# Gathering the experts' token slots from a high and a low part of the rows, with a weight ring of 15 slots

## The chip, the cores and the metric

## The reference

One model of two parts on 256 tokens of width 1024, all float32. The first part has one mixer (two depthwise convolutions) and one mixture of 32 experts; the second has two layers, each with self-attention in two forms, a cross-attention to 256 memory rows and a mixture of 16 experts. The change touches the three mixtures. Cut to these:

```python
def hierarchical_moe(h, ...):            # first part: 32 experts, two of them per token
    ...
    for e in range(N_EXPERTS):
        act = jax.nn.silu(t @ w1[e]) * (t @ w3[e])
        out = out + combine[:, e:e + 1] * (act @ w2[e])

def expert_choice_moe(h, w_router, w_gate, w_up, w_down):   # second part: 16 experts, 32 tokens each
    affinity = jax.nn.softmax((h @ w_router).astype(jnp.float32), axis=-1)
    gate, idx = lax.top_k(jnp.swapaxes(affinity, 1, 2), cap)
    x_in = jax.vmap(lambda hb, ib: hb[ib])(h, idx)
    a = jnp.einsum('becd,edf->becf', x_in, w_gate)
    u = jnp.einsum('becd,edf->becf', x_in, w_up)
    y = jnp.einsum('becf,efd->becd', jax.nn.silu(a) * u, w_down)
    y = y * gate[..., None].astype(y.dtype)
    return ...  # every y added to its token's row
```

## The kernel before, in words

**Weights.** All weights come through one buffer, `c.ring`, of `RING` (L25) slots of 1 MB (128 partitions x 2048 float32). `weight_stream` (L145) lists the loads in the order of use; there are 438. `sync_load` (L478) issues load n on SP's queue. From load 16 on it waits until the load 16 places earlier has been used up, which TensorE tells by the semaphore `weights_used`, counted up after the last matmul on a slot. SP's queue is in order, so one load that waits holds all behind it. The expert weights of stage 0 are 192 loads, those of stages 1 and 2 are 96 each.

**An expert stage.** I call the three mixtures expert stages 0, 1 and 2. A stage goes through batches of 128 slots: two experts of 64 slots in stage 0 (16 batches), four experts of 32 slots in stages 1 and 2 (4 batches each). First the router: 16 small matmuls (`tensor_route`, L1020, called in `tensor_route_one`, L1048, and `tensor_route_two`, L2188), then softmax and selection on VectorE and ScalarE, beside which TensorE runs matmuls without use on constants (`tensor_warm`, L553). The normed rows lie in `c.xr` (`normed_rows`), tokens on the partitions. For each batch VectorE writes a matrix of zeros and ones, `s.pick` (`vector_build_pick`, L1278), and `tensor_gather` (L1185) multiplies the rows by it: 8 column blocks times 2 token halves, 16 matmuls of 128x128 by 128 columns in float32, into two PSUM banks. `vector_gain` (L1289) takes them out as `s.slots`, times the norm's gain. Then come the gate and the up products, silu and product, a transpose, and the down product, each weight load in two halves (`tensor_halves`, L1195); the pick matrix is transposed (`tensor_pick`, L1226).

**The stage's end.** ScalarE takes a batch's down product out of PSUM as `s.y_high`, in the type float32r, and VectorE takes the remainder as `s.y_low` (L1351, L1308). `tensor_scatter` (L1236) adds both to the tokens' rows with 8 matmuls of 512 columns. Both buffers hold two batches, and ScalarE's write waits for the scatter four steps back.

**The order on TensorE** is written out in `tensor_experts` (L1246): gather of batch 0; then in step q the gate product of q, the scatter of q-2, the gather of q+1, the up product of q, the pick's transpose, the down product of q-1, the transpose of the hidden rows.

Of the kernel before, what the change touches and what calls it, by code (L numbers as in the profile page):

```python
# [8 lines left out]
F32 = mybir.dt.float32  # L9
# [8 lines left out]
P = 128  # L18
# [6 lines left out]
RING = 16  # L25
# [223 lines left out]
def program(nc, a, out, top):  # L249
# [59 lines left out]
    with ExitStack() as s1:  # L309
        route_one_memory(c, s1)  # L310
        tensor_turn_rows(c, ("ffn", 0), c.xr, (0, 1, 2, 3))
        scalar_turned(c, ("ffn", 0), (0, 1, 2, 3))
        vector_norm(c, ("ffn", 0))
        gpsimd_norm(c, ("ffn", 0))
        tensor_route_one(c)
        vector_route_one(c)
        scalar_route_one(c)
        with ExitStack() as s:
            m = experts_memory(c, s, 0, E1, C1, c.r1.pos, c.r1.wts)
            experts_programs(c, m)  # L320
        overflow(c)
    for l in range(1, L2 + 1):
# [18 lines left out]
        with ExitStack() as s:  # L341
            r = route_two_memory(c, s, l)
            tensor_turn_rows(c, ("ffn", l), c.xr, (0, 1, 2, 3))
            scalar_norm(c, ("ffn", l))
            vector_norm(c, ("ffn", l))
            gpsimd_norm(c, ("ffn", l))
            tensor_route_two(c, r)
            scalar_route_two(c, r)
            vector_route_two(c, r)
            m = experts_memory(c, s, l, E2, C2, r.pos, r.aff)  # L350
            experts_programs(c, m)
# [7 lines left out]
def signals(c, sem):  # L359
# [54 lines left out]
    halves = [(m, q, h) for m, q in each for h in range(2)]  # L414
    c.built, c.gathered, c.slots_in = sig("pick_built", each), sig("slots_gathered", halves), sig("slots_gained", halves)
# [731 lines left out]
def experts_memory(c, stack, m, E, C, pos, weight):  # L1147
# [7 lines left out]
    s.pick = sb(f"{tag}_pick", [P, 2, TT, P], stack)  # L1155
# [6 lines left out]
    s.y_high = sb(f"{tag}_out_high", [P, 2, D], stack, F32R)  # L1162
    s.y_low = sb(f"{tag}_out_low", [P, 2, D], stack, F32R)
    return s

# [19 lines left out]
def tensor_gather(c, s, q):  # L1185
    c.pe.wait_ge(*c.built.of(s.m, q))
    for h in range(2):
        for k in range(4 * h, 4 * h + 4):
            o = (k - 4 * h) * P
            for t in range(TT):  # L1190
                last = mm(c, c.psum[:, GATHERED[h], o:o + P], c.xr[:, t, k, :], s.pick[:, q % 2, t], t == 0, t == TT - 1)
        last.then_inc(*c.gathered.next(s.m, q, h))
# [33 lines left out]
def tensor_pick(c, s, q):  # L1226

    for t in range(TT):
        c.pe.transpose(c.psum[:, PICKED, t * P:(t + 1) * P], s.pick[:, q % 2, t], c.ident)
    for t in range(TT):  # L1230
        last = mm(c, c.psum[:, PICKED, T:T + s.per], s.pick[:, q % 2, t], s.weight[:, t, q * s.per:(q + 1) * s.per],
                  t == 0, t == TT - 1)
    last.then_inc(*c.picks.next(s.m, q))

def tensor_scatter(c, s, q):  # L1236
    for t in range(TT):
        pT = s.pickT[:, q % 2, t * P:(t + 1) * P]
        for half in range(2):
            o, cs = c.psum[:, OUT[2 * t + half], :], slice(half * 512, (half + 1) * 512)  # L1240
            mm(c, o, pT, s.y_high[:, q % 2, cs], q == 0, False)
            last = mm(c, o, pT, s.y_low[:, q % 2, cs], False, q == s.n - 1)
# [3 lines left out]
def tensor_experts(c, s):  # L1246
    pe, m, n = c.pe, s.m, s.n
    tensor_gather(c, s, 0)
# [49 lines left out]
def vector_experts(c, s):  # L1298
# [4 lines left out]
    for q in range(n + 2):  # L1303
        if q >= 2:
            for half in range(2):
                cs = slice(half * 512, (half + 1) * 512)
                vec.wait_ge(*c.out_high.of(m, q - 2, half))
                vec.scalar_tensor_tensor(out=s.y_low[:, q % 2, cs], in0=c.psum[:, DOWN[half], :],  # L1308
                                         scalar=s.slot_w[:, q % 2, 0:1], in1=s.y_high[:, q % 2, cs].bitcast(F32),
# [32 lines left out]
def scalar_experts(c, s):  # L1342
    act, m, n = c.act, s.m, s.n
    for q in range(n + 2):
        if q >= 2:
            act.wait_ge(*half_done(c, s, "down", q - 2))
            act.wait_ge(*c.pick_kept.of(m, q - 2))
            if q >= 4:
                act.wait_ge(*c.scattered.of(m, q - 4))
            for half in range(2):  # L1350
                act.activation(s.y_high[:, q % 2, half * 512:(half + 1) * 512], c.psum[:, DOWN[half], :], ACT.Copy,  # L1351
# [909 lines left out]
```

## Time and profile before

| | |
|---|---|
| median of 3 runs | 1609.04 us (1607.77 to 1614.01) |
| the profiled execution | 1613.77 us, of which the span is 1612.5 us |
| PE busy | 1441.6 us (89%), 6808 matmul records |
| weight loads of PE (PEld) busy | 787.5 us (49%) |
| DVE, ACT, POOL busy | 406.0, 219.9, 32.3 us |
| HBM read | 460.49 MB, 286 GB/s over the span |
| gather matmuls | 768 records, 94.9 us busy |
| mean granted clock of TensorE | 0.974 |

A busy share is over the whole span, in which stages with different limits follow each other: DMA moves some 420 GB/s in the three expert stages and far less between them. One float32 matmul of the program shows as two records, each with a weight load of its own (the stationary matrix is what a weight load brings into the array). A merged row gives the start, the length from the first start to the last end, and the number of records.

### The profile page before, as it was taken

What the parts mean: (1) busy time and instruction counts of PE and PEld (TensorE: products, weight loads), DVE (VectorE), ACT (ScalarE), POOL (GpSimd) and SP (SyncE); (2) the same over time, 40 slices, a digit from 0 to 9 for tenths busy, and PEclk for the clock granted to TensorE, in tenths of its full rate; (3) what the DMA queues carried; (4) which work ended last, traced back from release to release, by engine and by line L of the source; (5) the groups of instructions that cost most, each with busy time, mean ns of one, the idle gap of its engine ahead of it and who ended that gap; (6) DMA issues with size and microseconds to landing.
All of it is one profiled execution on the core that took longest, in us unless ns stands there. A gap on an engine that the chain in (4) does not pass through costs nothing. (4 is left out here: it accounts for less than half of the span.)

```text
span 1612.5 us, 16294 instructions
## 1 busy us (share of the span) xinstructions
PE 1441.6 (89%) x6808; PEld 787.5 (49%) x6808; DVE 406.0 (25%) x1044; ACT 219.9 (14%) x486; POOL 32.3 (2%) x81
## 2 busy tenths in 40 slices
PE   6999899999999998798897899877888888998785
PEld 5875645445454543555655633322456565533222
DVE  1871311111112111225522311000245323210002
ACT  2030201010101001214312100000133122000001
POOL 0000000000000000002000000000020000000000
PEclk9999899999999999898999999999999999899998
DMA  8932299999999999952031189999950131499996
GB/s 289 399 132 81 80 411 421 420 420 422 421 421 421 421 421 418 390 200 89 1 104 53 53 363 420 421 421 421 397 210 1 53 105 53 193 421 421 421 421 246
DMA packets 88328, 462.65 MB, mean 287 GB/s; under 512 B 13578, under 2 KB 15804, under 8 KB 38588
## 3 DMA queue, kind: packets, MB, share of 16 engines
q1 hardware_dynamic: 87964, 460.52, 71.5%
q8 instruction: 56, 0.92, 0.2%
q10 hardware_dynamic: 288, 1.05, 0.2%
q14 instruction: 20, 0.16, 0.0%
HBM read 460.49 MB, written 1.05 MB: 286 GB/s over the span
## 5 line engine op out<-in xcount | busy, mean ns | idle before, releaser
L550 PE MATMUL psum<-weight_ring,moe_slots 128*64 128x512 f32 (+1 forms) x2048 | 438.6, 594 | 36.0 <-DMA weight_ring<-w_gate 18.3
L550 PEld LDWEIGHTS psum<-weight_ring,moe_slots 128*64 128x64 f32 (+1 forms) x2048 | 130.9, 123 | 309.3 <-issue 303.9
L550 PE MATMUL psum<-weight_ring,moe_hiddenT 128*64 128x512 f32 (+1 forms) x1024 | 225.7, 595 | 23.1 <-DMA weight_ring<-w_down 21.2
L550 PE MATMUL psum<-weight_ring,columns 128*128 128x512 f32 (+3 forms) x464 | 166.9, 520 | 5.5 <-ACT columns L2030 2.0
L550 PEld LDWEIGHTS psum<-weight_ring,moe_hiddenT 128*64 128x64 f32 (+1 forms) x1024 | 74.7, 123 | 154.5 <-issue 154.3
L550 PE MATMUL psum<-columns,weight_ring 128*128 128x256 f32 x576 | 130.0, 388 | 5.9 <-ACT columns L654 5.9
L550 PEld LDWEIGHTS psum<-weight_ring,columns 128*128 128x128 f32 x464 | 85.1, 192 | 83.5 <-issue 70.4
L550 PEld LDWEIGHTS psum<-columns,weight_ring 128*128 128x128 f32 x576 | 111.8, 195 | 22.9 <-ACT columns L654 7.3
L1351 ACT ACTIVATE moe_out_high<-psum,moe_slot_weight 128x512 fp32r<-128x512 f32 x48 | 30.3, 683 | 555.4 <-PE psum L550 555.4
L1292 DVE TENSOR_TENSOR moe_slots<-psum,width_gains 128x512 f32<-128x512 f32 x48 | 33.2, 691 | 272.3 <-PE psum L550 272.3
L550 PE MATMUL psum<-moe_pick,normed_rows 128*128 128x128 f32 x768 | 94.9, 284 | 4.4 <-DVE moe_pick L1284 4.4
L550 PEld LDWEIGHTS psum<-moe_pick,normed_rows 128*128 128x128 f32 x768 | 93.1, 200 | 11.0 <-issue 5.0
L1308 DVE SCALAR_TENSOR_TENSOR moe_out_low<-psum,moe_slot_weight,moe_out_high 128x512 fp32r<-128x512 f32 x48 | 33.8, 746 | 239.3 <-ACT moe_out_high L1351 239.3
L1318 DVE TENSOR_TENSOR moe_hidden<-moe_gated,psum 128x512 f32<-128x512 f32 x24 | 25.0, 1042 | 262.7 <-PE psum L550 262.7
L550 PE MATMUL psum<-shape_constants 128*128 128x256 f32 x296 | 71.7, 400 | 0.0
L550 PEld LDWEIGHTS psum<-shape_constants 128*128 128x128 f32 x296 | 59.0, 202 | 11.6 <-issue 3.3
L550 PE MATMUL psum<-moe_out_high,moe_pickT 128*128 128x512 f32 x96 | 41.9, 436 | 11.6 <-DVE moe_out_low L1308 11.6
L1361 ACT ACTIVATE moe_gated<-psum 128x512 f32<-128x512 f32 x24 | 14.3, 598 | 259.4 <-PE psum L550 259.4
L870 DVE SCALAR_TENSOR_TENSOR mixed<-u_padded,taps_b,mixed 128x256 f32<-128x256 f32 x120 | 47.6, 476 | 0.0
L550 PE MATMUL psum<-moe_out_low,moe_pickT 128*128 128x512 f32 x96 | 39.1, 408 | 0.0
L634 PE MATMUL psum<-shape_constants,normed_rows 128*128 128x128 f32 x128 | 18.0, 301 | 21.4 <-ACT normed_rows L622 21.4
L580 POOL TENSOR_TENSOR norm_stats<-norm_stats,minus_half 128x2 f32<-128x2 f32 x12 | 8.3, 690 | 1358.2 <-DVE norm_stats L568 1358.2
(257 smaller groups left out, 1015.3 us busy)
## 6 DMA issues: line engine op xcount, KB each, us to landing
weight_ring<-w SPq DMA_DIRECT2D x192, 1024.0 KB, 20.5
weight_ring<-w_gate SPq DMA_DIRECT2D x64, 1024.0 KB, 19.2
weight_ring<-w_up SPq DMA_DIRECT2D x64, 1024.0 KB, 22.3
weight_ring<-w_down SPq DMA_DIRECT2D x64, 1024.0 KB, 26.3
weight_ring<-w_in SPq DMA_DIRECT2D x18, 1024.0 KB, 13.4
weight_ring<-w_mem_kv SPq DMA_DIRECT2D x8, 1024.0 KB, 15.0
weight_ring<-w_o SPq DMA_DIRECT2D x8, 1024.0 KB, 14.8
weight_ring<-w_out SPq DMA_DIRECT2D x4, 1024.0 KB, 14.6
```

The lines of the kernel that those rows point to most:

```text
L550: return c.pe.matmul(o, lhsT, rhs, start=start, stop=stop)
L580: c.pool.tensor_tensor(c.stats[:, 2, :], c.stats[:, 1, :], c.minus_half[:, 0:TT], ALU.pow).then_inc(*c.rstd.next(name))
L634: last = pe.transpose(c.psum[:, b, o:o + P], rows[:, t, k, :], c.ident)
L870: last = vec.scalar_tensor_tensor(out=dst[:, i, :], in0=window, scalar=weight(j, i), in1=dst[:, i, :], op0=ALU.mult, op1=ALU.add)
L1292: c.vec.tensor_tensor(s.slots[:, q % 2, 4 * h:4 * h + 4, :], c.psum[:, GATHERED[h], :].rearrange("p (k s) -> p k s", k=4), c.gains[:, s.ga ...
L1308: vec.scalar_tensor_tensor(out=s.y_low[:, q % 2, cs], in0=c.psum[:, DOWN[half], :], scalar=s.slot_w[:, q % 2, 0:1], in1=s.y_high[:, q % 2, ...
L1318: vec.tensor_tensor(s.hidden[:, :].rearrange("p (j n) -> p n j", j=KF), s.gated[:, :].rearrange("p (n j) -> p n j", j=KF), c.psum[:, UP, : ...
L1351: act.activation(s.y_high[:, q % 2, half * 512:(half + 1) * 512], c.psum[:, DOWN[half], :], ACT.Copy, scale=s.slot_w[:, q % 2, 0:1]).then_ ...
L1361: act.activation(s.gated[:, :], c.psum[:, GATE, :], ACT.Silu).then_inc(*c.silu.next(m, q))
```

## The change

`RING` goes from 16 to 15. Before the router of each stage ScalarE now copies `c.xr` into `s.rows_high` in the type float32r (two copies of 128x1024), and VectorE writes `s.rows_low`, the remainder (two subtractions of 128x1024). `s.pick` becomes float32r. The gather multiplies both parts, so its 16 float32 matmuls become 32 float32r matmuls, and TensorE waits once in a stage for `rows_low`. `s.y_high` and `s.y_low` hold one batch instead of two, and ScalarE's write waits for the scatter three steps back instead of four.

```diff
-RING = 16
+RING = 15
...
-        tensor_route_one(c)
-        vector_route_one(c)
-        scalar_route_one(c)
         with ExitStack() as s:
             m = experts_memory(c, s, 0, E1, C1, c.r1.pos, c.r1.wts)
+            scalar_rows_high(c, m)
+            vector_rows_low(c, m)
+            tensor_route_one(c)
+            vector_route_one(c)
+            scalar_route_one(c)
             experts_programs(c, m)
...
+            m = experts_memory(c, s, l, E2, C2, r.pos, r.aff)
+            scalar_rows_high(c, m)
+            vector_rows_low(c, m)
             tensor_route_two(c, r)
             scalar_route_two(c, r)
             vector_route_two(c, r)
-            m = experts_memory(c, s, l, E2, C2, r.pos, r.aff)
             experts_programs(c, m)
...
-    s.pick = sb(f"{tag}_pick", [P, 2, TT, P], stack)
+    s.pick = sb(f"{tag}_pick", [P, 2, TT, P], stack, F32R)
+    s.rows_high = sb(f"{tag}_rows_high", [P, TT, KD, P], stack, F32R)
+    s.rows_low = sb(f"{tag}_rows_low", [P, TT, KD, P], stack, F32R)
...
-    s.y_high = sb(f"{tag}_out_high", [P, 2, D], stack, F32R)
-    s.y_low = sb(f"{tag}_out_low", [P, 2, D], stack, F32R)
+    s.y_high = sb(f"{tag}_out_high", [P, D], stack, F32R)
+    s.y_low = sb(f"{tag}_out_low", [P, D], stack, F32R)
...
+def vector_rows_low(c, s):
+
+    c.vec.wait_ge(*c.rows_high.of(s.m))
+    for t in range(TT):
+        last = c.vec.tensor_tensor(s.rows_low[:, t], c.xr[:, t], s.rows_high[:, t].bitcast(F32), ALU.subtract)
+    last.then_inc(*c.rows_low.next(s.m))
+
+
+def scalar_rows_high(c, s):
+    c.act.wait_ge(*c.scaled_v.of(("ffn", s.m)))
+    c.act.wait_ge(*c.scaled_a.of(("ffn", s.m)))
+    for t in range(TT):
+        last = c.act.activation(s.rows_high[:, t], c.xr[:, t], ACT.Copy)
+    last.then_inc(*c.rows_high.next(s.m))
...
             for t in range(TT):
-                last = mm(c, c.psum[:, GATHERED[h], o:o + P], c.xr[:, t, k, :], s.pick[:, q % 2, t], t == 0, t == TT - 1)
+                mm(c, c.psum[:, GATHERED[h], o:o + P], s.rows_high[:, t, k, :], s.pick[:, q % 2, t], t == 0, False)
+                last = mm(c, c.psum[:, GATHERED[h], o:o + P], s.rows_low[:, t, k, :], s.pick[:, q % 2, t],
+                          False, t == TT - 1)
...
 def tensor_experts(c, s):
     pe, m, n = c.pe, s.m, s.n
+    pe.wait_ge(*c.rows_low.of(m))
     tensor_gather(c, s, 0)
...
-            if q >= 4:
-                act.wait_ge(*c.scattered.of(m, q - 4))
+            if q >= 3:
+                act.wait_ge(*c.scattered.of(m, q - 3))
```

The other lines of the diff declare the two semaphores, read `s.pick` as float32 where it is transposed, and drop the index `q % 2` from the two output buffers.

On TensorE, the gather of the first batch of stage 0 (`moe_pick` is the matrix of zeros and ones, `normed_rows` the rows) stands before as

```order
22 L550 MATMUL psum<-route_chosen,shape_constants 128x32 x5
23 L550 MATMUL psum<-moe_pick,normed_rows 128x128 x16
24 L550 MATMUL psum<-weight_ring,moe_slots 64x512 x16
```

and of the change as

```order
22 L556 MATMUL psum<-route_chosen,shape_constants 128x32 x5
23 L556 MATMUL psum<-moe_pick,moe_rows_high 128x128
24 L556 MATMUL psum<-moe_pick,moe_rows_low 128x128
25 L556 MATMUL psum<-moe_pick,moe_rows_high 128x128
26 L556 MATMUL psum<-moe_pick,moe_rows_low 128x128
...
54 L556 MATMUL psum<-moe_pick,moe_rows_low 128x128
55 L556 MATMUL psum<-weight_ring,moe_slots 64x512 x16
```

The 16 matmuls in a row became 32 that alternate between the two parts; the place in the order is the same.

On VectorE, ahead of the router of stage 1 (`r_stats` is the router's first step), before

```order
357 L611 TENSOR_SCALAR normed_rows<-residual,norm_stats 128x1024
358 L662 TENSOR_SCALAR columns<-psum,width_gains 128x256 x4
359 L2218 TENSOR_REDUCE r_stats<-psum 128x2
```

and of the change

```order
358 L617 TENSOR_SCALAR normed_rows<-residual,norm_stats 128x1024
359 L668 TENSOR_SCALAR columns<-psum,width_gains 128x256 x4
360 L1179 TENSOR_TENSOR moe_rows_low<-normed_rows,moe_rows_high 128x1024 x2
361 L2245 TENSOR_REDUCE r_stats<-psum 128x2
```

The two subtractions stand between the norm and the router, in VectorE's order.

On SP's queue, from the mixer's weights to the experts' of stage 0, with the waits, before

```order
35 L486 DMA weight_ring<-w_out 128x4x512 x3
36 L486 DMA weight_ring<-w_out 128x4x512 [waits weights_used]
37 L486 DMA weight_ring<-w_mem_kv 128x4x512 [waits weights_used] x2
38 L486 DMA weight_ring<-w 128x2048 [waits weights_used]
39 L486 DMA weight_ring<-w 128x2048 [waits rows_scaled_scalar,rows_scaled_vector]
40 L486 DMA weight_ring<-w 128x2048 [waits weights_used] x190
```

and of the change

```order
35 L492 DMA weight_ring<-w_out 128x4x512 x2
36 L492 DMA weight_ring<-w_out 128x4x512 [waits weights_used] x2
37 L492 DMA weight_ring<-w_mem_kv 128x4x512 [waits weights_used] x2
38 L492 DMA weight_ring<-w 128x2048 [waits rows_scaled_scalar,rows_scaled_vector]
39 L492 DMA weight_ring<-w 128x2048 [waits weights_used] x191
```

The waits begin one load earlier, and every load behind waits for the one that stands 15 places ahead of it.

## Rows read from the trace of the kernel before

**Rows 1.** Windows: us; PE, PEld, DVE, ACT, POOL busy; PEclk, DMA share, GB/s.

```profile
202.00:635.00 433.00, 425.43 (x2210) 201.28 (x2206) 75.04 (x178) 34.67 (x59) 0.00 (x0) 1.00 1.01 420
932.00:1134.00 202.00, 175.22 (x892) 63.06 (x888) 18.14 (x52) 8.24 (x14) 0.00 (x0) 1.00 1.01 419
1391.50:1593.50 202.00, 175.38 (x894) 63.18 (x890) 18.15 (x52) 8.24 (x14) 0.00 (x0) 1.00 1.00 416
```

**Rows 2.** SP's waits ahead of stage 0 and of stage 2: total us, times, longest.

```profile
SPq L486 <- PE psum L550: 32.5, 1, 32.5
...
SPq L486 <- PE psum L550: 37.0, 1, 37.0
```

**Rows 3.** Timeline of PE: waits for the last loads of stages 0, 1, 2.

```profile
635.20 3.68 PE L550 MATMUL psum<-weight_ring,moe_hiddenT 128*64 128x512 f32 x16 [1.28 <-DMA weight_ring<-w]
...
1134.03 3.63 PE L550 MATMUL psum<-weight_ring,moe_hiddenT 128*32 128x512 f32 x16 [1.32 <-DMA weight_ring<-w_down]
...
1593.65 3.63 PE L550 MATMUL psum<-weight_ring,moe_hiddenT 128*32 128x512 f32 x16 [1.30 <-DMA weight_ring<-w_down]
```

**Rows 4.** Chain piece of float32 matmuls (layer 2); timeline of PE in a scatter.

```profile
1339.48 14.02 PE psum L550 x32
...
249.20 0.39 PE L550 MATMUL psum<-moe_out_low,moe_pickT 128*128 128x512 f32 x1
249.44 0.40 PE L550 MATMUL psum<-moe_out_high,moe_pickT 128*128 128x512 f32 x1
```

**Rows 5.** Timeline of PE: first gathers of the stages, routers' matmuls.

```profile
173.26 7.01 PE L550 MATMUL psum<-route_weights,columns 128*128 128x36 f32 x32 [1.06 <-DVE columns L662]
...
191.43 3.84 PE L550 MATMUL psum<-moe_pick,normed_rows 128*128 128x128 f32 x32 [1.19 <-DVE moe_pick L1284]
...
907.11 3.72 PE L550 MATMUL psum<-route_weights,columns 128*128 128x16 f32 x32 [1.06 <-DVE columns L662]
...
921.24 5.47 PE L550 MATMUL psum<-moe_pick,normed_rows 128*128 128x128 f32 x32 [1.58 <-DVE moe_pick L1284]
...
1379.84 6.56 PE L550 MATMUL psum<-moe_pick,normed_rows 128*128 128x128 f32 x32 [1.58 <-DVE moe_pick L1284]
```

**Rows 6.** Windows around the routers and first gathers, columns as in rows 1.

```profile
173.90:180.00 6.10, 6.10 (x30) 6.10 (x30) 0.00 (x0) 0.00 (x0) 0.00 (x0) 0.50 0.00 0
...
911.20:914.40 3.20, 3.20 (x10) 2.35 (x9) 1.37 (x6) 1.51 (x2) 0.00 (x0) 0.50 0.00 0
...
921.50:924.70 3.20, 3.20 (x16) 3.20 (x16) 0.00 (x0) 0.00 (x0) 0.00 (x0) 0.50 0.00 0
924.90:931.10 6.20, 5.42 (x35) 2.69 (x35) 2.55 (x10) 0.00 (x0) 0.00 (x0) 1.00 0.01 3
...
1379.90:1385.50 5.60, 5.60 (x26) 5.60 (x27) 0.69 (x1) 0.00 (x0) 0.00 (x0) 0.50 0.00 0
1385.70:1390.80 5.10, 4.32 (x25) 1.59 (x25) 1.86 (x9) 0.00 (x0) 0.00 (x0) 1.00 0.02 3
```

**Rows 7.** Timelines of DVE and ACT at stage 1's router; lines of 128x1024 operations.

```profile
910.86 0.19 DVE L2218 TENSOR_REDUCE r_stats<-psum 128x2 f32<-128x32 f32 x1 [3.90 <-PE psum L550]
...
911.31 0.23 ACT L2206 ACTIVATE r_affinity<-r_affinity 128x32 f32<-128x32 f32 x1 [4.82 <-DVE r_affinity L2219]
...
L574 ACT ACTIVATE squares<-residual 128x1024 f32<-128x1024 f32 x10 | 10.6, 1059 | 142.8 <-DVE residual L705 88.4 <-DVE residual L2162 33.2 <-DVE residual L1338 13.4
L622 ACT ACTIVATE normed_rows<-residual,norm_stats 128x1024 f32<-128x1024 f32 x8 | 17.2, 2146 | 9.2 <-POOL norm_stats L580 9.2
...
L901 DVE TENSOR_TENSOR mixed<-mixed,layer_mean 128x1024 f32<-128x1024 f32 x1 | 1.2, 1224 | 0.0
```

**Rows 8.** Lines: stage 0's products, ScalarE's output copy; busy, mean ns, idle before.

```profile
L550 PE MATMUL psum<-weight_ring,moe_slots 128*64 128x512 f32 x1024 | 227.7, 595 | 6.2 <-DMA weight_ring<-w 5.3 <-DVE moe_slots L1292 0.8
L550 PE MATMUL psum<-weight_ring,moe_hiddenT 128*64 128x512 f32 x512 | 114.4, 597 | 1.9 <-DMA weight_ring<-w 1.9
L1351 ACT ACTIVATE moe_out_high<-psum,moe_slot_weight 128x512 fp32r<-128x512 f32 x48 | 30.3, 683 | 555.4 <-PE psum L550 555.4
```

More of the change, by code:

```diff
@@ L414, in signals @@
     halves = [(m, q, h) for m, q in each for h in range(2)]
+    c.rows_high = sig("rows_high", [(m,) for m, _ in batches])
+    c.rows_low = sig("rows_low", [(m,) for m, _ in batches])
     c.built, c.gathered, c.slots_in = sig("pick_built", each), sig("slots_gathered", halves), sig("slots_gained", halves)
@@ L1228, in tensor_pick @@
     for t in range(TT):
-        c.pe.transpose(c.psum[:, PICKED, t * P:(t + 1) * P], s.pick[:, q % 2, t], c.ident)
+        c.pe.transpose(c.psum[:, PICKED, t * P:(t + 1) * P], s.pick[:, q % 2, t].bitcast(F32), c.ident)
     for t in range(TT):
-        last = mm(c, c.psum[:, PICKED, T:T + s.per], s.pick[:, q % 2, t], s.weight[:, t, q * s.per:(q + 1) * s.per],
+        last = mm(c, c.psum[:, PICKED, T:T + s.per], s.pick[:, q % 2, t].bitcast(F32), s.weight[:, t, q * s.per:(q + 1) * s.per],
                   t == 0, t == TT - 1)
@@ L1240, in tensor_scatter @@
             o, cs = c.psum[:, OUT[2 * t + half], :], slice(half * 512, (half + 1) * 512)
-            mm(c, o, pT, s.y_high[:, q % 2, cs], q == 0, False)
-            last = mm(c, o, pT, s.y_low[:, q % 2, cs], False, q == s.n - 1)
+            mm(c, o, pT, s.y_high[:, cs], q == 0, False)
+            last = mm(c, o, pT, s.y_low[:, cs], False, q == s.n - 1)
     last.then_inc(*c.scattered.next(s.m, q))
@@ L1307, in vector_experts @@
                 vec.wait_ge(*c.out_high.of(m, q - 2, half))
-                vec.scalar_tensor_tensor(out=s.y_low[:, q % 2, cs], in0=c.psum[:, DOWN[half], :],
-                                         scalar=s.slot_w[:, q % 2, 0:1], in1=s.y_high[:, q % 2, cs].bitcast(F32),
+                vec.scalar_tensor_tensor(out=s.y_low[:, cs], in0=c.psum[:, DOWN[half], :],
+                                         scalar=s.slot_w[:, q % 2, 0:1], in1=s.y_high[:, cs].bitcast(F32),
                                          op0=ALU.mult, op1=ALU.subtract).then_inc(*c.out_low.next(m, q - 2, half))
@@ L1347, in scalar_experts @@
             act.wait_ge(*c.pick_kept.of(m, q - 2))
-            if q >= 4:
-                act.wait_ge(*c.scattered.of(m, q - 4))
+            if q >= 3:
+                act.wait_ge(*c.scattered.of(m, q - 3))
             for half in range(2):
-                act.activation(s.y_high[:, q % 2, half * 512:(half + 1) * 512], c.psum[:, DOWN[half], :], ACT.Copy,
+                act.activation(s.y_high[:, half * 512:(half + 1) * 512], c.psum[:, DOWN[half], :], ACT.Copy,
                                scale=s.slot_w[:, q % 2, 0:1]).then_inc(*c.out_high.next(m, q - 2, half))
```

## The prediction

> **What bounds the kernel now.** I read the windows by stage first, because the busy share of the page is a mean over stages with different limits. In the three expert stages DMA is busy throughout at 416 to 420 GB/s [rows 1], so each stage lasts as long as its bytes need. PE is nearly as busy in stage 0, 425 of 433 us, and has room in stages 1 and 2, 175 of 202 us. Next, the waits of SP's queue: ahead of a stage it sits for 32.5 us (stage 0) to 37.0 us (stage 2) on one wait for PE [rows 2]; stage 1 looks the same. The ring is then full, and no byte moves until PE frees the first slot, at the end of the first half of the first gate product. Last, PE's timeline near the end of each stage: it waits for the last loads, 1.28, 1.32 and 1.30 us each time [rows 3]. So a stage's end is the time of its first freed slot, plus the bytes not yet loaded by then at 420 GB/s, plus a fixed tail. PE's speed inside a stage drops out as long as PE keeps up, and PE's speed ahead of the first freed slot counts in full.
>
> **The ring, 16 to 15 slots.** When the first slot comes free, 15 loads lie there instead of 16. One more load of 1,048,576 bytes has to come behind it at 420 GB/s [rows 1]: 2.5 us in each stage, 7.5 us in all. Between the stages the transfers are far ahead of their use, and nothing there waits longer. This is the surest term; its bounds are 7.4 and 7.6.
>
> **The gather.** The change is meant to be cheaper on PE, so I looked for what sets the gather's pace. A float32 matmul of 512 columns stands as two records at 14.02 / 32 = 0.44 us each, while the scatter's float32r matmuls of 512 columns start 249.44 - 249.20 = 0.24 us apart, one record each [rows 4]. So float32 streams the columns twice in each of two records, and float32r once in one. Before, a batch's gather is 16 matmuls, 32 records: 32 weight loads and 32 double passes of 128 columns. Of the change it is 32 loads and 32 single passes. The columns are halved, the loads are not. The router's matmuls show what loads cost with hardly any columns: 32 records of 16 columns took 3.72 us, against 3.84 us for the gather's 32 of 128 [rows 5]. So it is the loads that pace the gather at the upper clock, and 128 single columns hide under a load as 128 double ones do. At the lower clock it is the same: 7.01 us for 32 records of 36 columns, 6.56 us for a first gather [rows 5, 6]. I take 0 for the gather's own time. Its bounds are the same pace and half of it, since nothing in the rows shows a float32r load by itself without 512 columns to hide it.
>
> At the lower clock 32 loads took 7.01 us, 0.22 us each [rows 5, 6]. The Trainium skill (TensorE: Matmul & The Clock Gate, LDWEIGHTS) gives a load's time as its columns over 1.2, which is 107 ns for 128 whatever the clock. By it a first gather at the lower clock would fall from 6.56 to about 3.4 us and the sum by some 3 us; the row says otherwise, and the row decides.
>
> **The clock at the first gathers.** This is the term that I am least sure of. At stages 1 and 2 the gather of batch 0 begins at the lower level, because PE had little to do during the selection. Before, it comes out of the gather at the upper one: 0.50 in 921.5 to 924.7 and 1.00 from 924.9; 0.50 to 1385.5 and 1.00 from 1385.7 [rows 6]. The router's streams, full of loads and thin in columns, did the opposite: the clock stayed at 0.50 through all of 173.9 to 180.0, and the stream at 907.1 to 910.8 was followed by 0.50 at 911.2 [rows 5, 6]. The new gather carries half of the columns per load. I take it to leave the clock where it was, as the router's streams did. Then stage 1's gather lasts 6.56 us, as stage 2's does now, instead of 5.47 [rows 5]: 1.1 us. And both first gate halves, 16 records at 3.63 us as in the down product [rows 3], begin at the lower level. At worst they take twice as long, 3.6 us more; at best nothing more; I take half, 1.8 us each, since the gate's own columns bring the clock up. The sum is 1.1 + 1.8 + 1.8 = 4.7 us, with bounds 0 and 8.3. In stage 0 the gather runs at the upper level, behind the long filler on constants; I take 0 there.
>
> **High and low parts.** Two copies on ScalarE, about 1.06 us each as the 128x1024 squares, and two subtractions of 1.22 us on VectorE [rows 7]. They stand ahead of the router's steps on both engines, while PE does the router's matmuls. At stage 1 ScalarE is free from 911.31 - 4.82 = 906.49 and VectorE has to be at r_stats at 910.86 [rows 7]. 906.5 + 2.1 + 2.4 = 911.0 or a little over with the handover: 0.3 us late, on the chain that leads to the gather. At stages 0 and 2 the router's matmuls run at the lower clock and last longer (7.01 us at stage 0 [rows 5]), which covers it. If the copies cost what the strided scaling does, 2.146 us [rows 7], it is some 2.5 us at stage 1 and a little at stage 2. I take 0.3, bounds 0 and 3. PE's wait for `rows_low` is over long before the gather (911 against 921).
>
> **One output buffer and PE's place in it.** ScalarE's copy already waits 555.4 us in 24 waits for the down product [rows 8], some 23 us a batch, and the scatter three steps back lies ahead of that product on PE. The new wait is met when it is reached: 0. No transfer is added.
>
> **Sum:** 7.5 + 0 + 4.7 + 0.3 = 12.5 us. The profiled execution took 1613.77 us, 4.7 us above the median of the runs, so it would become 1626.3; against the median, 1609.04 + 12.5 = **1621.5 us**. With the bounds of its terms the case reaches from 1616.4 to 1627.9.
>
> **Rivals.**
>
> *The clock returns as before.* Then only the ring and the 0.3 us are left, 7.8 us, 1616.8 us. For it: the new gather is not as thin as the router's streams.
>
> *The gather gets faster after all: not slower.* If a float32r load costs half of what the float32 loads show, all three first gathers halve: (3.84 + 5.47 + 6.56) / 2 = 7.9 us earlier [rows 5]. Against 7.8 us from ring and subtractions the time is 1608.9 us, no change. It decides once the first gathers save over 7.8 us together, which needs nearly the whole half. Inside the stages the gain is lost, since DMA sets their length [rows 1]. The Trainium skill (FP8 and Floating Point Precision, TensorE Precision Notes) counts four passes for true FP32 and a single truncated one for reduced; on passes alone, two parts would cost half, and this rival would be the forecast. The rows with few columns speak against it.
>
> *The gathers inside stage 0 get slower.* PE's room there is small: it waits for loads 5.3 + 1.9 = 7.2 us in all [rows 8]. With the ring's 2.5 us that makes 9.7 us, over 15 gathers some 0.65 us each; more than that, and PE becomes stage 0's bound. If each gather fell to the lower level, 6.56 instead of 3.84 us [rows 5], that were 2.7 x 15 = 41 us, less 9.7, on top of 12.5: about 1653 us. Against it: the clock of stage 0 is 1.00 in all its waits and scatters [rows 1], and dense products stand on both sides of each gather.
>
> **How the numbers follow.** Chances: forecast 0.58, clock as before 0.26, faster gather 0.10, slower gathers in stage 0 0.06. About 0.5% (8 us) is what a measurement here can tell from no change. The forecast's case is above that but for its low end: 0.54 of 0.58. The second case at 7.8 us lies just below it, so I give 0.10 of its 0.26 to slower and the rest to same. The third is same, with a little for faster. Sums: slower 0.70, same 0.27, faster 0.03. The range takes in the forecast's 1616.4 to 1627.9, the second case at 1616.8 and, since the runs before already spread over 6 us, some 3 us below and 1 above: 1613 to 1629.
>
> **What would show it.** Right: the new gather still takes about 3.7 us a batch at the upper clock; stages 1 and 2 show 0.50 through the first gather and into the gate; SP's first load of a stage is followed by DMA at 420 GB/s for one load more; PE waits for loads more often in stage 0. Wrong: a gather near 2 us a batch, a granted clock at 1.00 as soon as now, or PE without waits in stage 0.

## The result, and the profile after

The change took **1620.32 us**, median of 4 runs (1619.68 to 1621.65), against 1608.4 us (1606.7 to 1614.01) for the kernel before, run beside it: a ratio of 1.0069, with a 95% interval of 1.0043 to 1.0095. In six more runs it took 1620.29 us (1617.45 to 1622.82) against 1609.16, a ratio of 1.007 (1.0053 to 1.0087). So it is slower by some 11 us. The profiled execution took 1621.65 us, with a span of 1620.3 us; the profiled execution of before was long for its kernel, so the two spans lie only 7.8 us apart.

The page of the change, its busy times and its gather's groups (busy us, mean ns of one, idle time before):

```profile
PE 1442.7 (89%) x6808; PEld 785.9 (49%) x6808; DVE 413.2 (26%) x1050; ACT 225.6 (14%) x492; POOL 32.3 (2%) x81
...
L556 PE MATMUL psum<-moe_pick,moe_rows_high 128*128 128x128 f32 x384 | 92.7, 286 | 4.6 <-DVE moe_pick L1311 4.6
...
L556 PE MATMUL psum<-moe_pick,moe_rows_low 128*128 128x128 f32 x384 | 93.0, 287 | 0.0
```

The two groups add up to 185.7 us where the gather had 94.9, but that is a trap: their records alternate, each is still open when the next one starts, and a group's busy time then counts every overlap in both. PE's own total moved from 1441.6 to 1442.7 us. The pace has to be read from the starts. PE's timeline of the change, first gather of stage 0, then the router and first gather of stage 1, the router of stage 2, and the waits for the last loads of the three stages:

```profile
191.70 0.30 PE L556 MATMUL psum<-moe_pick,moe_rows_high 128*128 128x128 f32 x1 [1.28 <-DVE moe_pick L1311]
191.84 0.28 PE L556 MATMUL psum<-moe_pick,moe_rows_low 128*128 128x128 f32 x1
191.95 0.28 PE L556 MATMUL psum<-moe_pick,moe_rows_high 128*128 128x128 f32 x1
...
637.88 3.68 PE L556 MATMUL psum<-weight_ring,moe_hiddenT 128*64 128x512 f32 x16 [1.29 <-DMA weight_ring<-w]
...
907.83 3.72 PE L556 MATMUL psum<-route_weights,columns 128*128 128x16 f32 x32 [1.06 <-DVE columns L668]
...
922.39 0.45 PE L556 MATMUL psum<-moe_pick,moe_rows_high 128*128 128x128 f32 x1 [1.68 <-DVE moe_pick L1311]
922.63 0.42 PE L556 MATMUL psum<-moe_pick,moe_rows_low 128*128 128x128 f32 x1
922.85 0.41 PE L556 MATMUL psum<-moe_pick,moe_rows_high 128*128 128x128 f32 x1
...
929.04 0.41 PE L556 MATMUL psum<-moe_pick,moe_rows_low 128*128 128x128 f32 x1
930.24 14.79 PE L556 MATMUL psum<-weight_ring,moe_slots 128*32 128x512 f32 x64 [0.78 <-DVE moe_slots L1319]
...
1141.79 3.63 PE L556 MATMUL psum<-weight_ring,moe_hiddenT 128*32 128x512 f32 x16 [1.37 <-DMA weight_ring<-w_down]
...
1368.31 3.72 PE L556 MATMUL psum<-route_weights,columns 128*128 128x16 f32 x32 [1.06 <-DVE columns L668]
...
1602.21 3.63 PE L556 MATMUL psum<-weight_ring,moe_hiddenT 128*32 128x512 f32 x16 [1.29 <-DMA weight_ring<-w_down]
```

In stage 0 the matmuls start 0.11 us apart, 32 of them in 3.7 us, as before [rows 5]. In stage 1 they start 0.21 us apart. The rows of the routers and of the waits for the last loads, with those of SP below, cut an execution into sections; for the kernel before the routers are in [rows 5] and the waits in [rows 3]. SP's queue of the change, its first load after the long wait ahead of each stage:

```profile
199.93 0.80 SPq L492 DMA_DIRECT2D weight_ring<-w  x2
...
936.43 0.33 SPq L492 DMA_DIRECT2D weight_ring<-w_up  x1
...
1396.91 0.33 SPq L492 DMA_DIRECT2D weight_ring<-w_up  x1
```

The same of the kernel before:

```profile
199.73 0.80 SPq L486 DMA_DIRECT2D weight_ring<-w  x2
...
931.14 5.99 SPq L486 DMA_DIRECT2D weight_ring<-w_gate  x6
...
1390.84 5.99 SPq L486 DMA_DIRECT2D weight_ring<-w_gate  x6
```

And its router of stage 2, which began at 1363.56 in PE's timeline and took longer than that of stage 1 [rows 5]:

```profile
1363.56 5.57 PE L550 MATMUL psum<-route_weights,columns 128*128 128x16 f32 x32 [1.06 <-DVE columns L662]
```

I call F the time from a router's first matmul to SP's first load, S the time from there to the start of the down half that waits for the stage's last load, and G the stretch from there to the next router. Each number in this table is a difference of two such rows (us; the lower rows are kernels of the next section). In brackets behind G stands the granted clock over that stretch, from windows:

| profiled execution | S0 | G to 1 | F1 | S1 | G to 2 | F2 | S2 | span |
|---|---|---|---|---|---|---|---|---|
| before, 16 slots | 435.5 | 271.9 (0.96) | 24.0 | 202.9 | 229.5 (0.97) | 27.3 | 202.8 | 1612.5 |
| the change | 438.0 | 270.0 (0.97) | 28.6 | 205.4 | 226.5 (0.99) | 28.6 | 205.3 | 1620.3 |
| the change, second profile | 437.8 | 269.4 (0.97) | 29.6 | 205.3 | 226.5 (0.99) | 28.6 | 205.3 | 1618.4 |
| 15 slots alone (second) | 437.5 | 269.6 (0.97) | 24.0 | 205.3 | 231.5 (0.96) | 24.0 | 205.3 | 1611.5 |
| 16 slots with both parts | 435.0 | 272.3 (0.96) | 26.8 | 202.8 | 230.9 (0.96) | 26.5 | 202.7 | 1615.4 |
| the change, 64 columns | 437.6 | 269.5 (0.97) | 26.6 | 205.3 | 229.3 (0.98) | 28.6 | 205.2 | 1619.5 |
| the change, gather undone | 437.7 | 272.2 (0.96) | 24.1 | 205.3 | 231.5 (0.96) | 24.0 | 205.4 | 1619.6 |
| the change with filler | 437.5 | 269.7 (0.96) | 23.0 | 205.3 | 229.3 (0.97) | 23.0 | 205.3 | 1609.0 |
| before with filler | 435.1 | 275.7 (0.94) | 23.0 | 202.9 | 231.5 (0.95) | 23.0 | 202.8 | 1607.8 |
| the change, high part alone | 435.6 | 272.2 (0.96) | 25.2 | 205.2 | 229.9 (0.96) | 23.2 | 205.3 | 1612.2 |
| 17 slots alone | 432.6 | 274.4 (0.94) | 23.7 | 200.3 | 230.0 (0.96) | 23.7 | 200.2 | 1602.5 |

Between before and the change the stages are longer by 2.48, 2.47 and 2.49 us, F1 by 4.57 and F2 by 1.32, and the two G are shorter by 1.96 and 3.01. The rest (the time before the first router, the F of stage 0, the tail) makes -0.6, and the sum is the 7.8 us between the spans.

### The profile page after: what moved, and what is told of

The parts are those of the page before. It is cut to its first block and busy times, and to the rows that moved or that the text cites. A ratio compares the mean times of both kernels' runs of the same rounds, so it can differ in the third digit from the quotient of the medians.

```text
span 1620.3 us, 16312 instructions
## 1 busy us (share of the span) xinstructions
PE 1442.7 (89%) x6808; PEld 785.9 (49%) x6808; DVE 413.2 (26%) x1050; ACT 225.6 (14%) x492; POOL 32.3 (2%) x81
## 5 line engine op out<-in xcount | busy, mean ns | idle before, releaser
L556 PE MATMUL psum<-weight_ring,moe_slots 128*64 128x512 f32 (+1 forms) x2048 | 444.4, 600 | 39.8 <-DMA weight_ring<-w_gate 19.2
L556 PE MATMUL psum<-moe_pick,moe_rows_high 128*128 128x128 f32 x384 | 92.7, 286 | 4.6 <-DVE moe_pick L1311 4.6
L556 PE MATMUL psum<-moe_pick,moe_rows_low 128*128 128x128 f32 x384 | 93.0, 287 | 0.0
L556 PEld LDWEIGHTS psum<-moe_pick,moe_rows_high 128*128 128x128 f32 x384 | 78.0, 203 | 10.5 <-issue 9.8
L556 PEld LDWEIGHTS psum<-moe_pick,moe_rows_low 128*128 128x128 f32 x384 | 78.2, 204 | 0.7
L1388 ACT ACTIVATE moe_gated<-psum 128x512 f32<-128x512 f32 x24 | 14.3, 598 | 273.1 <-PE psum L556 273.1
## 6 DMA issues: line engine op xcount, KB each, us to landing
weight_ring<-w_out SPq DMA_DIRECT2D x4, 1024.0 KB, 14.3
```

Of the source, the lines that this page charges most:

```text
L556: return c.pe.matmul(o, lhsT, rhs, start=start, stop=stop)
L1388: act.activation(s.gated[:, :], c.psum[:, GATE, :], ACT.Silu).then_inc(*c.silu.next(m, q))
```

## The experiments

### The ring

**15 slots alone** (the kernel before with one number changed):

```diff
-RING = 16
+RING = 15
```

> The kernel before with 15 slots in the ring and nothing else changed. Theory A (each slot of the ring is worth one load of 2.5 us at the start of each expert stage): 7.5 us slower than before, between 6 and 9; the granted clock of the first gathers as before. Theory B (the loads are far enough ahead that a slot is worth nothing, and the whole difference comes from the work ahead of the first gate product): no difference, under 2 us.

Measured: 1613.07 us (12 runs) against 1609.5 (34 runs), ratio 1.003 (1.0013 to 1.0047), which is 4.8 us with an interval of 2.1 to 7.6. Once more, beside the change on one chip:

> 15 slots alone once more, on the same chip as the change. By the sections (A) 7.5 us over the kernel before, by the totals so far (B) 3 to 5. First freed slot to last load in the three stages 437.5 to 438, 205.2 and 205.2 us either way.

Measured: 1613.53 us against 1609.16, ratio 1.0026 (1.0012 to 1.0039), 4.2 us, 1.9 to 6.3. The sections of its profile say 2.1, 2.4 and 2.5 us, 7 us over the three stages. The stages lose what was forecast and the medians lose less, both times; the part on the sum shows where the rest may lie.

**17 slots alone.** Room came from holding one batch in `s.y_high` and `s.y_low`, as in the change, and from putting five small buffers of other stages into memory that is idle at that time.

```diff
-RING = 16
+RING = 17
...
-    s.y_high = sb(f"{tag}_out_high", [P, 2, D], stack, F32R)
-    s.y_low = sb(f"{tag}_out_low", [P, 2, D], stack, F32R)
+    s.y_high = sb(f"{tag}_out_high", [P, D], stack, F32R)
+    s.y_low = sb(f"{tag}_out_low", [P, D], stack, F32R)
...
```

> The kernel before with 17 slots: the two output buffers for one batch each, as in the change, and a few buffers of the mixers laid into buffers that are idle then (the convolution's mean and roots into the second memory keys, the attention weights into the columns). No high and low parts. Theory A: 2.5 us less in each expert stage, 7.5 us faster than before as a whole, and the single output buffer costs nothing. Theory B (a slot is worth nothing): no difference.

Measured: 1601.99 us (8 runs) against 1607.9, ratio 0.9958 (0.9943 to 0.9972): 5.9 us between the medians, where I expected 7.5. SP's first load of stage 1, and in PE's timeline the wait for its last one:

```profile
928.80 8.95 SPq L486 DMA_DIRECT2D weight_ring<-w_gate  x7
```

```profile
1129.08 3.63 PE L550 MATMUL psum<-weight_ring,moe_hiddenT 128*32 128x512 f32 x16 [1.35 <-DMA weight_ring<-w_down]
```

200.3 us instead of 202.9; stage 0 gave 2.9 and stage 2 gave 2.6. Inside a stage a slot is worth one load time in both directions; in the medians it is again worth less. This kernel also carries the single output buffer, and shows no cost of it.

### What paces the gather

**64 columns instead of 128**, from the third batch of a stage on:

```diff
+            o, w = (k - 4 * h) * P, P if q < 2 else P // 2
...
+                to, pick = c.psum[:, GATHERED[h], o:o + w], s.pick[:, q % 2, t, 0:w]
+                mm(c, to, s.rows_high[:, t, k, :], pick, t == 0, False)
+                last = mm(c, to, s.rows_low[:, t, k, :], pick,
...
```

> The change, but from batch 2 of a stage on the gather moves only 64 of the 128 columns of the pick matrix and only these are taken out (the other half of the slots keeps older contents, so the result is not the reference's). Weight loads: as many as in the change. Theory A (the loads set the gather's pace): a gather with 64 columns takes as long as one with 128, 3.5 to 3.8 us. Theory D (the single passes set it, and the change already gained from them): about half, near 2 us.

Measured: one run of 1620.91 us. PE's timeline in a steady gather of stage 0:

```profile
420.13 0.28 PE L556 MATMUL psum<-moe_pick,moe_rows_high 128*128 128x64 f32 x1
420.24 0.28 PE L556 MATMUL psum<-moe_pick,moe_rows_low 128*128 128x64 f32 x1
```

Again 0.11 us from start to start, with half of the columns. **The high part alone** halves the matmuls and with them the loads:

```diff
-                mm(c, c.psum[:, GATHERED[h], o:o + P], s.rows_high[:, t, k, :], s.pick[:, q % 2, t], t == 0, False)
-                last = mm(c, c.psum[:, GATHERED[h], o:o + P], s.rows_low[:, t, k, :], s.pick[:, q % 2, t],
-                          False, t == TT - 1)
+                last = mm(c, c.psum[:, GATHERED[h], o:o + P], s.rows_high[:, t, k, :], s.pick[:, q % 2, t],
+                          t == 0, t == TT - 1)
```

> The change with the gather of the high part alone: 16 float32r matmuls a batch instead of 32, so the low part is missing from the slots. If the weight loads pace the gather (A), a gather inside stage 0 takes about 1.8 us instead of 3.6, and the first gathers of stages 1 and 2 about 3.4 instead of 6.8. If the columns or the number of records did not matter, it would stay at 3.6 (B). Inside the stages nothing is gained either way: first freed slot to the last load 437.5, 205.2 and 205.2 us as in the change, because the transfers set it. Router to first freed slot at stages 1 and 2: 3 to 5 us under the change's 28.6. One time: 1611 to 1617 us.

Measured: one run of 1613.55 us. First gathers of stages 0 and 1 in its timeline of PE:

```profile
189.32 1.97 PE L556 MATMUL psum<-moe_pick,moe_rows_high 128*128 128x128 f32 x16 [1.28 <-DVE moe_pick L1310]
...
919.79 3.64 PE L556 MATMUL psum<-moe_pick,moe_rows_high 128*128 128x128 f32 x16 [1.67 <-DVE moe_pick L1310]
```

Half of the loads, half of the time, at either level of the clock. With the run before it this shows that the columns do not pace the gather: neither halving them nor halving the passes of a column helps at 128 columns. What paces it is the number of matmuls, each with a load of 128 columns; no run halves the loads without the matmuls. F1 and F2 are 25.2 and 23.2 us, the second a little below what I expected. The stages hardly gain: 205.2 and 205.3 us as expected; stage 0 came out at 435.6 instead of the 437.5 that I expected, a point that I come back to.

**The gather twice**, from the second batch of a stage on:

```diff
-            for t in range(TT):
+            for t in (range(TT) if q == 0 else [*range(TT), *range(TT)]):
```

> The change, with every gather but the first of a stage done twice over (the second time starts the sums anew, so the values are the same): 32 more loads, 3.6 us more of TensorE for each of 15 gathers in stage 0 and 3 in stages 1 and 2. Theory A (inside a stage TensorE has room only up to what it now waits for loads, some 7.2 us and the 2.5 us of the ring in stage 0, over 20 us in stages 1 and 2): stage 0 becomes longer by 15 x 3.6 - 9.7 = 44 us, stages 1 and 2 not at all; the kernel 44 us slower than the change. Theory E (the transfers hide the gathers altogether): no difference.

Measured: one run of 1665.02 us, 44.7 over the change's median. In stage 0 (lines; busy, mean ns, idle before) PE no longer waits for any load:

```profile
L556 PE MATMUL psum<-weight_ring,moe_slots 128*64 128x512 f32 x1024 | 228.8, 600 | 0.8 <-DVE moe_slots L1319 0.8
...
L556 PE MATMUL psum<-weight_ring,moe_hiddenT 128*64 128x512 f32 x512 | 114.2, 597 | 0.0
```

Fifteen more gathers of 3.6 us are 54 us. The change's room in stage 0 is 10.2 us, in the same groups:

```profile
L556 PE MATMUL psum<-weight_ring,moe_slots 128*64 128x512 f32 x1024 | 227.9, 595 | 9.1 <-DMA weight_ring<-w 8.3 <-DVE moe_slots L1319 0.8
...
L556 PE MATMUL psum<-weight_ring,moe_hiddenT 128*64 128x512 f32 x512 | 114.4, 597 | 1.9 <-DMA weight_ring<-w 1.9
```

54 - 10.2 = 43.8, close to the 44.7 of this one run. The price of a slower gather is right, and so is the bound from which it counts; the change just doesn't reach it.

### The clock at the first gathers

**16 slots with both parts written.** The low part goes to a buffer that nobody reads, so that the memory suffices, and the gather reads the high part twice.

```diff
-RING = 15
+RING = 16
...
-    s.rows_low = sb(f"{tag}_rows_low", [P, TT, KD, P], stack, F32R)
+    s.rows_low = c.normed_memory
...
-                last = mm(c, c.psum[:, GATHERED[h], o:o + P], s.rows_low[:, t, k, :], s.pick[:, q % 2, t],
+                last = mm(c, c.psum[:, GATHERED[h], o:o + P], s.rows_high[:, t, k, :], s.pick[:, q % 2, t],
```

> The change with 16 slots in the ring. To make room, the low part is written to a buffer that nothing reads, and the gather reads the high part twice, so the result lacks the low part and counts the high one double; engines, instructions and waits are those of the change. Theory A: the ring's 7.5 us are gone, what stays is the clock at the first gathers of stages 1 and 2, some 3 to 6 us over before. Theory B: as slow as the change, some 12 us over before.

Measured: 1617.42 us (11 runs) against 1609.5, ratio 1.005 (1.0033 to 1.0067): 8.0 us, 5.3 to 10.8, where I expected 3 to 6. So the change has a second loss beside the ring, and by the medians a larger one than I gave it. Its S are those of 16 slots, and its F1 and F2, 26.8 and 26.5 us, lie 2.5 to 2.8 us over the 24.0 of the old gather: less than the 4.5 and 4.6 of the change's profile, because the lower clock ended earlier here. Its windows from the first gather of stage 1 on (us; PE, PEld, DVE, ACT, POOL busy; PEclk, DMA share, GB/s):

```profile
921.50:931.50 10.00, 9.22 (x39) 6.95 (x40) 2.55 (x10) 0.00 (x0) 0.00 (x0) 0.50 0.01 2
931.70:936.00 4.30, 4.30 (x26) 1.22 (x26) 0.00 (x0) 0.00 (x0) 0.00 (x0) 1.00 0.31 63
```

It holds the parts and the gather together; the next kernel parts them.

**The change with its gather undone:** 15 slots, the parts written, the gather from the float32 rows.

```diff
-    s.pick = sb(f"{tag}_pick", [P, 2, TT, P], stack, F32R)
+    s.pick = sb(f"{tag}_pick", [P, 2, TT, P], stack)
...
-                mm(c, c.psum[:, GATHERED[h], o:o + P], s.rows_high[:, t, k, :], s.pick[:, q % 2, t], t == 0, False)
-                last = mm(c, c.psum[:, GATHERED[h], o:o + P], s.rows_low[:, t, k, :], s.pick[:, q % 2, t],
-                          False, t == TT - 1)
+                last = mm(c, c.psum[:, GATHERED[h], o:o + P], c.xr[:, t, k, :], s.pick[:, q % 2, t], t == 0, t == TT - 1)
...
```

> The change with only the gather undone: 15 slots, one output buffer, both parts of the rows written, but the gather multiplies the float32 rows as before (the two parts are not read). Router's first matmul to the first freed slot at stages 1 and 2: 24.0 and 23.7 us with 15 slots alone, 28.6 and 28.6 in the change. If the clock after the new gather costs the difference (A), this kernel is back at 24.0 to 24.5 and 23.7 to 24.0. If writing the parts costs it (B), it stays at 28 or more. By A the time is some 4 to 9 us below the change.

Measured: 1614.14 us (12 runs) against 1610.81, ratio 1.0021 (1.0007 to 1.0035): 3.3 us over before, where the change is 11 to 12 over; between the two medians lie 6.2 us. F1 and F2 are back at 24.1 and 24.0. PE's timeline at stage 1, and SP's first load:

```profile
924.58 5.44 PE L556 MATMUL psum<-moe_pick,normed_rows 128*128 128x128 f32 x32 [1.67 <-DVE moe_pick L1309]
930.80 12.25 PE L556 MATMUL psum<-weight_ring,moe_slots 128*32 128x512 f32 x64 [0.78 <-DVE moe_slots L1317]
```

```profile
934.45 0.33 SPq L492 DMA_DIRECT2D weight_ring<-w_up  x1
```

With the old gather the first gate half takes 934.45 - 930.80 = 3.65 us; in the change it takes 936.43 - 930.24 = 6.19. But for the type of the pick matrix nothing but the gather differs between these two kernels, so the new gather is what leaves the lower clock to the gate. Whether that is due to the single passes or to something else in the type, no run shows.

**Filler ahead of the first gathers.** In stages 1 and 2 PE runs 11 useless matmuls on constants instead of 8 during the selection, and 3 more while VectorE writes the pick matrix; in the change, and in the kernel before:

```diff
-    tensor_warm(c, 0, 8)
+    tensor_warm(c, 0, 11)
...
     tensor_positions(c, l, E2, r.chosen)
+    tensor_warm(c, 0, 3)
```

> The change, and in stages 1 and 2 more filler on constants: 11 instead of 8 float32 matmuls during the selection and 3 more between the positions and the first gather. Theory A: the clock is at 1.00 in the first gathers and gate halves of both stages; each first slot comes free some 5 us earlier than in the change, so some 10 us faster than the change, 2 to 4 us over before (7.5 for the ring, less what the kernel before loses to its own low clock there). Theory C (the low clock lies there, but the time is set elsewhere): within 2 us of the change.

> The kernel before with the same filler in stages 1 and 2. Theory A: its first gathers last 3.8 us instead of 5.5 and 6.6, so 4 us faster than before, between 3 and 6. Theory C: no difference.

Measured: the change with filler 1611.74 us (12 runs), ratio 1.0021 (1.0004 to 1.0038), 2.2 us over before and 8.6 below the change; the kernel before with filler 1607.74 us, ratio 0.9988 (0.9972 to 1.0004), which can't be told from no change. Windows of the change with filler at stage 1 (us; PE, PEld, DVE, ACT, POOL busy; PEclk, DMA share, GB/s):

```profile
920.00:926.00 6.00, 5.22 (x40) 3.98 (x42) 2.55 (x10) 0.00 (x0) 0.00 (x0) 1.00 0.01 3
926.50:928.00 1.50, 1.50 (x10) 0.47 (x8) 0.00 (x0) 0.00 (x0) 0.00 (x0) 1.00 0.00 0
```

The clock is at 1.00 in the gather and the gate, and F1 and F2 are 23.0 us in both kernels. So the old gather gains only some 1 us a stage on its usual 24.0; the 4 us in all that I expected came from one execution. The new gather keeps the upper level here; that starting at it is not always enough shows in the change's second profile at stage 1, where the lower clock begins 1.3 us into the gather:

```profile
916.50:923.00 6.50, 4.49 (x29) 3.71 (x28) 3.90 (x19) 0.00 (x0) 0.00 (x0) 1.00 0.00 0
923.30:933.30 10.00, 9.22 (x34) 5.43 (x35) 2.55 (x10) 0.00 (x0) 0.00 (x0) 0.50 0.01 2
```

The filler takes away what the gather lost and leaves the ring: with it in both, the change is 1611.74 - 1607.74 = 4.0 us slower, about what 15 slots cost alone.

**The change again, in more runs,** beside 15 slots alone:

> The change itself, in more runs, beside 15 slots alone on the same chip. By the sections of the profiles (A) it is 12 us over the kernel before (7.5 for the ring, 4.6 for the clock after the first gathers, some tenths for the parts) and 4 to 5 over 15 slots alone. By the totals of the runs so far (B) the ring is worth 3 to 5 and the gather's clock 8 to 9: then it is some 8 over 15 slots alone.

Measured: 1620.29 us against 1613.53, 6.8 us between them: more than the 4 to 5 of the one reading, less than the 8 of the other.

### A version that beats both

**17 slots and the filler** on the kernel before:

> The kernel before with 17 slots and with the filler of the third and fourth run in stages 1 and 2. Theory A: the 7.5 us of the slot and the 2 to 4 us of the clock add up: 9.5 to 11.5 us faster than before, the fastest of all.

Measured: 1600.22 us (7 runs), ratio 0.9956 (0.9936 to 0.9975), 7.7 us between the medians. With 17 slots alone it was 0.9958; the filler's own gain is again too small to be told from none, and the whole is less than the 9.5 that I expected at least.

## Why the prediction was right

1621.5 us was predicted and 1620.3 measured. The likeliest case is the one that came, and its mechanism is found again in the profile; that the total is so close is luck in part, because two terms missed in opposite directions. The steps one by one:

**The ring: right in the stages, too large in the total.** The forecast was 2.5 us a stage; the table has 2.48, 2.47, 2.49. The windows of the change's stages 0 and 1 show why, with DMA at the same rate as before [rows 1]:

```profile
202.00:637.00 435.00, 425.22 (x2212) 201.65 (x2208) 75.06 (x178) 34.68 (x59) 0.00 (x0) 1.00 1.01 420
938.00:1141.00 203.00, 175.23 (x890) 63.34 (x886) 18.14 (x52) 8.24 (x14) 0.00 (x0) 1.00 1.01 420
...
```

By the totals 15 slots alone cost 4.2 and 4.8 us, with intervals that end at 6.3 and 7.6; the term had 7.5, with bounds of 7.4 and 7.6. So "nothing there waits longer" for the stretches between the stages was not the whole of it: their time changes by some us with the granted clock, as the sum below shows.

**The gather's own pace: right.** 0.11 us a matmul at the upper clock, as before; the runs with 64 columns and with half the loads rule out the columns and leave the loads, or the matmuls that carry them. The Trainium skill (FP8 and Floating Point Precision, TensorE Precision Notes) counts four passes for true FP32; of the reduced type it says only that it is truncated on reading, which I take as one pass. By that count this gather would have halved, and the trace of this case disagrees for matmuls of 128 columns: 32 records took 3.84 us before [rows 5], and 32 started 0.11 us apart in the change.

**The clock at the first gathers: right mechanism, size too small, and not the same in every execution.** Windows of the change from the first gathers of stages 1 and 2 on:

```profile
921.80:935.30 13.50, 12.13 (x44) 8.01 (x46) 3.00 (x14) 0.00 (x0) 0.00 (x0) 0.50 0.00 1
935.50:940.00 4.50, 4.50 (x32) 1.26 (x28) 0.00 (x0) 0.00 (x0) 0.00 (x0) 1.00 0.55 177
...
1382.60:1396.10 13.50, 12.72 (x46) 8.13 (x48) 2.56 (x10) 0.00 (x0) 0.00 (x0) 0.50 0.01 1
```

Before, 1.00 came back inside the gather [rows 6]; now 0.50 stays through all of it and most of the first gate half. Against the kernel with the gather undone, F1 is longer by 4.5 us and F2 by 4.6, together 9.1 where the step had 4.7 and bounds to 8.3. One execution is no firm base here either. From the gather's start to SP's first load it is 9.87 us in both stages with the gather undone (934.45 - 924.58), and 14.04 (936.43 - 922.39) and 14.34 in the change. The same two rows give 12.7 and 14.3 in the change's second profile, 12.7 twice with 16 slots and both parts, 12.7 and 14.4 with 64 columns, 12.7 and 13.8 with the gather twice; the first gathers of all these are of one kind. So the loss of both stages together is 8.6 us in the profile shown and 5.6 to 7.3 in the four others: over the 4.7 each time, and inside the bounds but for the first. In the profile shown, stage 1's 4.5 come from the gather (929.04 + 0.41 - 922.39 = 7.06 instead of 5.44: 1.6), the gate half (2.5 where I took 1.8) and 0.4 ahead of the gather.

For stage 2 the mistake was to take one execution for the kernel: there the gather before stood at 6.56 us [rows 5] behind a slow router (5.57 us, above), so I counted no loss in the gather itself. That router was the execution's own, too: in the change it took 3.72 us. In the profiles of 15 slots alone and of the gather undone, stage 2 looks like stage 1: PE's timeline of the first shows

```profile
1377.33 5.47 PE L550 MATMUL psum<-moe_pick,normed_rows 128*128 128x128 f32 x32 [1.58 <-DVE moe_pick L1284]
```

The Trainium skill (TensorE: Matmul & The Clock Gate, LDWEIGHTS) gives a load's time as its columns over 1.2, without a term for the clock. The trace agrees at the upper level (0.11 us) and disagrees at the lower one, where the same loads stood 0.21 us apart.

**The parts: 0.3 forecast, none found.** Timelines of DVE and of ACT in the change, ahead of stage 1's router:

```profile
909.12 2.36 DVE L1179 TENSOR_TENSOR moe_rows_low<-normed_rows,moe_rows_high 128x1024 fp32r<-128x1024 f32 x2 [1.45 <-ACT moe_rows_high L1187]
```

```profile
907.10 2.00 ACT L1187 ACTIVATE moe_rows_high<-normed_rows 128x1024 fp32r<-128x1024 f32 x2
```

The subtractions end at 909.12 + 2.36 = 911.48, the router's matmuls at 907.83 + 3.72 = 911.55: in time by 0.07 us. The copies took 1.0 us each, the lower of my two bounds. F1 with the parts written and the old gather is 24.1 us, without the parts 24.0.

**The single output buffer: 0, right.** ScalarE's copy still waits for the down product and not for the scatter (lines of the change; before it was 555.4 us [rows 8]):

```profile
L1378 ACT ACTIVATE moe_out_high<-psum,moe_slot_weight 128x512 fp32r<-128x512 f32 x48 | 30.3, 683 | 557.4 <-PE psum L556 557.4
```

**The sum** came out well because two misses met. By the medians the ring cost 4.2 to 4.8 us (15 slots alone) where I had 7.5, and the rest of the change 6.8 us over that (8.0 with 16 slots in both) where I had 5.0: 3 us too much and 2 to 3 too little. Between the two profiled executions it looks otherwise again: the stages make +7.4, F1 and F2 +5.9, because F2 of before was long, and the two G -5.0, which the forecast had at 0.

So the stretches between the stages matter, and the table shows that they go with the granted clock. G to 2 is 226.5 us at 0.99, 229.3 to 229.5 at 0.98 and 0.97, and 229.9 to 231.5 at 0.96 and 0.95. G to 1 is 269.4 to 270.0 at 0.97, 269.7 to 272.3 at 0.96, and 274.4 and 275.7 at 0.94. Windows of G to 2 in the change, the second run of 15 slots alone, and 16 slots with both parts, one block each:

```profile
1141.70:1368.30 226.60, 195.24 (x834) 127.78 (x835) 83.48 (x206) 57.77 (x154) 13.81 (x33) 0.99 0.36 131
```

```profile
1131.60:1363.20 231.60, 202.12 (x834) 132.61 (x835) 83.73 (x206) 57.20 (x153) 13.84 (x33) 0.96 0.36 129
```

```profile
1136.60:1367.50 230.90, 202.03 (x834) 133.01 (x834) 83.70 (x206) 57.72 (x154) 13.80 (x33) 0.96 0.36 133
```

They hold the same 834 matmuls. One could think that the loss at the first gathers comes with a gain later, since both profiles of the change have 226.5; but the third kernel has the same gather and 230.9. G to 1 tends to be shorter with fewer slots, 269.4 to 272.2 us with 15, 271.9 to 275.7 with 16 and 274.4 with 17, which is about what the ring's medians lack; but the ranges overlap, and what sets the clock in these stretches was not tried and stays open.

**The rivals.** *The clock returns as before* is refuted by the 0.50 up to 935.3 and 1396.1. *The gather gets faster* is refuted by the 0.11 us and by the two kernels on its pace. *The gathers in stage 0 get slower* didn't happen: the stage grew by the ring's 2.48 us alone, PE's waits for loads grew from 7.2 [rows 8] to 10.2 us, and its price was right where it was forced.

## What to carry to other kernels

Before a matmul is split into cheaper types, find out whether its columns or its weight loads set its pace: at 128 columns per load of 128 the starts stayed 0.11 us apart whatever the type, so two cheap passes cost as much as one dear one. Memory taken from a full prefetch ring is paid for in every stage that its transfers bound, one load time per slot and stage here (the medians of the whole kernel show some two thirds of it), and can be weighed against any saving on an engine that has room there. And take each term's base from more than one execution where the clock has a part in it: one profile showed stage 2 with a slower router and gather than any of the next profiles of that gather with 15 slots, and the loss at the first gathers came out between 5.6 and 8.6 us in five profiles.

## What the runs showed of the hardware that I had not expected

- The lower clock outlasts the thin stream that found it: 16 gate records of 512 columns went by almost wholly at 0.50 in the change, 6.19 us instead of 3.65, before 1.00 came back. With 16 slots and both parts 1.00 came back sooner, at 931.7 us in the windows above.
- The new gather at the lower clock doesn't bring the upper one back (0.50 to its end in both stages of the change), while the float32 gather with as many loads did [rows 6]. Started at the upper clock it kept it with the filler, but not in stage 1 of the change's second profile.
- A section can look shorter because its start moved. Stage 0 shows 435.6 us with half the loads in the gather, against 437.5 to 438.0, but S counts from the first freed slot, and in that kernel the first gate half of stage 0 ran at the lower clock. PE's start of the gate, SP's first load and the clock between them, with the high part alone:

```profile
192.07 5.35 PE L556 MATMUL psum<-weight_ring,moe_slots 128*64 128x512 f32 x16 [0.78 <-DVE moe_slots L1318]
...
197.45 0.81 SPq L492 DMA_DIRECT2D weight_ring<-w  x2
...
192.40:195.60 3.20, 3.20 (x10) 0.93 (x8) 0.27 (x2) 0.00 (x0) 0.00 (x0) 0.50 0.02 5
```

In the change the gate of stage 0 starts at 196.25:

```profile
196.25 7.09 PE L556 MATMUL psum<-weight_ring,moe_slots 128*64 128x512 f32 x32 [0.78 <-DVE moe_slots L1319]
```

The first slot comes free 5.4 us after the gate's start there, and 199.93 - 196.25 = 3.7 us after it in the change. From the start of the gate to the wait for the last load it is 441.0 us against 441.6, so halving the gather gained stage 0 hardly anything, as the transfers' bound has it.
